# Router of a two-layer mixture-of-experts step with its weights stationary in four column groups

## The chip, the cores and the metric

The kernel runs on one core of a Trainium2 chip. The metric is the device time of one execution in microseconds. Matrix work is done by TensorE (PE), which writes to PSUM; VectorE (DVE), ScalarE (ACT) and GpSimd (POOL) do the rest; SyncE (SP) issues most of the DMAs. Each engine runs its own instructions in order, and they wait for each other through semaphores.

## The reference

One step of a diffusion backbone with two layers over 128 context and 256 latent tokens of width 1024, all in float32. What matters here is the end of the attention half of a layer and the router:

```python
y = jnp.einsum('blm,md->bld', jnp.concatenate([o_na, o_sc, o_da], axis=-1), w_out)
x = _post_norm(x, gate1 * y, ln1_g, ln1_b)           # layer_norm(ALPHA * x + gate1 * y) * g + b
h = _layer_norm(x) * (1 + scale2) + shift2
x = _post_norm(x, gate2 * _moe(h, ...), ln2_g, ln2_b)

def _moe(h, w_router, b_router, w1, w3, w2):
    scores = jax.nn.sigmoid(jnp.einsum('bld,de->ble', h, w_router).astype(jnp.float32))   # 16 experts
    ...
```

The best of four groups of experts and its top two experts are chosen from these scores, and the tokens are gathered expert by expert.

## The kernel before

The 384 tokens are three tiles (`t` = 0, 1, 2) of 128 rows. A Python loop over two layers (`Fori` over `L`) holds every engine's program, written out by hand, so each engine's order of work is the order of the calls in its block.

PSUM is shared out ahead of time by `psum_plan` (L125): five slots, A, B and C of two banks each (banks 0, 2 and 4 on), D (bank 6) and E (bank 7). A product has a slot and a turn in it. `claim` (L316) waits until the product that had the slot's turn before has been read, `produced` (L320) says that a product is there, `await_product` (L323) waits for that, `read_out` (L327) gives the slot back and `await_read` (L330) waits for that.

The stretch of the change, in order, per layer:

- `out_proj` (L615) on TensorE multiplies the mixed heads of a tile with the four items of the output weights, 256 columns at a time, into a slot of two banks ("y" 0, 1, 2 in A, B, C). For tile 2 it tells VectorE after half of the columns (`y_half`).
- VectorE makes from it the residual, the first norm, the second norm and the modulation (`first_residual`, `first_gain`, `modulate`, L1385 to L1419), and so `h2` of the tile. The order (L1421 to L1432) is tile 0, tile 1 without its modulation, the first half of tile 2's residual (`last_residual(0)`), `modulate(1)`, `last_residual(1)`, `first_gain(2)`, `modulate(2)`. `h2_ready` counts the tiles.
- In layer 0 only, TensorE does half of the next layer's first modulation, `first_mods(..., 0)` (L846), into bank 6, after a claim of "index", which has slot D; the other half, `first_mods(..., 1)` (L855), comes after the router.
- The router on TensorE goes tile by tile (L847 to L853): `router_T` (L639) transposes the eight 128x128 chunks of `h2` into two banks; ScalarE copies them to `hT` in one instruction (`h2T_out`, L1067) and issues the store of `h2` to `h2_d`; `router` (L644) multiplies each chunk, as the stationary operand, with 16 columns of the router's weights `routw`, so the logits come out with the tokens on the partitions; ScalarE takes their exponential (`logit_exps`, L1075). A float32 matmul is two instructions of TensorE, a transpose one.
- VectorE then makes scores, ranks, counts and the tables of blocks (from L1455 on). `maskb` goes to TensorE for the places of the tokens (`place`, L863). `lead_ready` and later semaphores start the loads of expert weights on SP (L418 on) and the gathers of tokens from `h2_d` on GpSimd.

Of the kernel before, what the change touches and what calls it, by code (L numbers as in the profile page):

```python
# [38 lines left out]
E = 16  # L39
# [121 lines left out]
def hybrid_step_kernel(nc, walls, experts_in, x_in, cond_in, cache_in, bias_in, conv_in, lam_in, lamc_in, gain_in,  # L161
# [7 lines left out]
    with ExitStack() as ctx:  # L169
# [24 lines left out]
        ln_b = sb("ln_b", [P, 2, D])  # L194
        wide = sb("wide", [P, 1280])
        mrow = sb("mrow", [P, 4, 256])
# [8 lines left out]
        gain = sb("gain", [P, P])  # L205
        routw = sb("routw", [P, KC, E])
        broute = sb("broute", [P, E])
# [5 lines left out]
        condv = head[:, 512:528].rearrange("p (c k) -> p c k", c=2)  # L213
        conds = head[:, 528:560].rearrange("p (a c k) -> p a c k", a=2, c=2)
        mrow1 = head[:, 0:512].rearrange("p (v n) -> p v n", v=2)
        sq = wide[:, 768:1152].rearrange("p (t d) -> p t d", t=TILES)
# [73 lines left out]
        y_half = sem("y_half")  # L290
        h2_ready, h2_stored = sem("h2_ready"), sem("h2_stored")
        mask_ready, sel_ready, sidx_ready = sem("mask_ready"), sem("sel_ready"), sem("sidx_ready")
        who_ready, table_ready, from_ready = sem("who_ready"), sem("table_ready"), sem("from_ready")
# [87 lines left out]
        def _(sp):  # L381
# [7 lines left out]
            with sp.Fori(0, DEPTH) as L:  # L389
# [70 lines left out]
        def _(pe):  # L460
# [154 lines left out]
            def out_proj(L, t):  # L615
# [7 lines left out]
                for n in range(4):  # L623
                    w = item(L, W_OUT0 + n).rearrange("p (k n) -> p k n", k=KC)
                    for k in range(KC):
                        ins = pe.matmul(y[:, 256 * n:256 * n + 256], mix[:, k, t * P:(t + 1) * P], w[:, k, :],  # L626
                                        start=(k == 0), stop=(k == KC - 1), skip_group_check=True)
# [176 lines left out]
            with pe.Fori(0, DEPTH) as L:  # L804
# [42 lines left out]
                router_T(L, 0)  # L847
                pe.wait_ge(router_in_s, 48)
                router(L, 0)
# [6 lines left out]

                pe.wait_ge(constb_ready, 3)
                pe.wait_ge(mask_ready, L + 1)
# [52 lines left out]
        def _(act):  # L911
# [54 lines left out]
            with act.Fori(0, DEPTH) as L:  # L966
# [100 lines left out]
                def h2T_out(t):  # L1067
                    name = ("h2T", t)
# [6 lines left out]
                def logit_exps(t):  # L1075

                    name = ("logit", t)
                    await_product(act, L, name)
# [102 lines left out]
        def _(dve):  # L1181
# [81 lines left out]
            dve.tensor_copy(constb[:, 2 * P:3 * P], wide[:, P:2 * P]).then_inc(constb_ready, 1)  # L1263
            dve.wait_ge(constb_ready, 3)

            with dve.Fori(0, DEPTH) as L:
# [126 lines left out]

                def last_residual(half_n):

                    name, t = ("y", 2), 2
                    if half_n == 0:
# [3 lines left out]
                    c = slice(512 * half_n, 512 * half_n + 512)  # L1401
                    ins = tt(wide[:, c], bank(name, 2)[:, half_n, :], gate_b[:, 1, c], ALU.mult)
                    if half_n == 0:
                        link(ins)
# [3 lines left out]
                    link(stt(x[:, t, c], x[:, t, c], ALPHA, wide[:, c], ALU.mult, ALU.add))  # L1408
                    link(dve.bn_stats(stats[:, (3 + 2 * t) % 3, half_n, :], x[:, t, c]))
                    if half_n == 1:  # L1410
                        variance(3 + 2 * t)

# [16 lines left out]
                modulate(1)  # L1429
                last_residual(1)  # L1430
                first_gain(2)
                modulate(2)  # L1432
# [209 lines left out]
        def _(pool):  # L1642
# [36 lines left out]
            pool.dma_start(wide[:, 0:2 * P], const_in[:, N_KEPT:N_CONST]).then_inc(router_in_s, 16)  # L1679
            pool.dma_start(routw[:, :, :], router_in).then_inc(router_in_s, 16)  # L1680
            pool.dma_start(broute[:, :], brouter_in.partition_broadcast(P)).then_inc(router_in_s, 16)
# [221 lines left out]
```

## Time and profile before

| | us |
|---|---|
| median of 3 runs | 941.71 |
| lowest, highest | 937.28, 941.95 |
| profiled execution | 941.68 |
| its span, first to last instruction | 940.0 |

Busy shares of the span: TensorE 82%, its weight loads 54%, VectorE 34%, ScalarE 23%, GpSimd 11%. The mean granted clock of TensorE is 0.909 of 2.4 GHz. The profile is of one execution: its groups of instructions give a mean duration, its timeline and its chain of waits give dates in microseconds from the start of the span. In the chain each piece is followed back to what released it; a start there is when the piece before let it go, which can be later than its own first instruction.

### The profile page before, as it was taken

The numbers are of one execution on the slowest core, as the hardware profiler recorded it, in microseconds if no ns is written. First come the engines' busy times: TensorE is split into PE (matmuls) and PEld (weight loads), VectorE is DVE, ScalarE is ACT, GpSimd is POOL, SyncE is SP. The second block draws the span as 40 slices with busy tenths as digits, with TensorE's granted clock in tenths as the row PEclk, the third lists the DMA queues.
The fourth block names the chain that finished last, engine by engine and source line by source line (L and its number), as shares of the span: only waits on it lengthen the run. The fifth ranks groups of instructions, "written<-read, shape, count | busy, mean of one in ns | idle before, by whom it ended". The sixth has DMA issues, their size and how long they took to land.

```text
span 940.0 us, 13466 instructions
## 1 busy us (share of the span) xinstructions
PE 771.2 (82%) x4094; PEld 503.7 (54%) x4095; DVE 316.9 (34%) x737; ACT 214.3 (23%) x496; POOL 105.7 (11%) x160
## 2 busy tenths in 40 slices
PE   4899999877987799999329999988799578899900
PEld 1685555545875654545128655555488565445500
DVE  1202203553685410101083131245628660001137
ACT  0320111554000122222124001045500102222220
POOL 0410100000010111113243000000000001001020
PEclk8699999999986799999859999989999579999965
DMA  9983395597064799899384423329520479983251
GB/s 377 409 269 130 143 398 233 215 366 313 1 227 189 298 415 427 320 423 371 102 346 162 180 89 107 125 75 377 204 90 1 158 279 419 423 334 134 90 157 67
DMA packets 37747, 221.83 MB, mean 236 GB/s; under 512 B 4688, under 2 KB 5280, under 8 KB 20784
## 3 DMA queue, kind: packets, MB, share of 16 engines
q1 hardware_dynamic: 18288, 154.24, 41.2%
q0 software_dynamic: 12064, 49.37, 14.3%
q10 hardware_dynamic: 7328, 17.38, 5.1%
q8 instruction: 35, 0.57, 0.2%
q14 instruction: 32, 0.26, 0.1%
HBM read 193.65 MB, written 27.33 MB: 235 GB/s over the span
## 4 chain that ended last, share of the span: by engine, by line
PE 70%; DVE 10%; DMA 7%; issue 6%; ACT 3%; POOL 1%; ACTq 1%; SPq 1%; DVEq 0%; POOLq 0%
PE psum L543 20%; PE psum L681 8%; PE psum L626 7%; PE psum L540 7%; PE psum L690 6%; PE psum L707 4%; DMA big<-in_experts 3%; PE psum L494 3%; PE psum L478 3%; PE psum L718 3%; PE psum L659 2%; DMA big<-in_weights 2%; PE psum L648 2%; PE psum L672 1%; PE psum L562 1%
## 5 line engine op out<-in xcount | busy, mean ns | idle before, releaser
L543 PE MATMUL psum<-big 128*128 128x384 f32 x576 | 186.8, 486 | 0.0
L543 PEld LDWEIGHTS psum<-big 128*128 128x128 f32 x576 | 109.1, 190 | 74.8
L1607 DVE SCALAR_TENSOR_TENSOR shared<-shared,psum 128x256 f32<-128x256 f32 x28 | 11.8, 422 | 233.3 <-ACT shared L1109 233.3
L626 PE MATMUL psum<-big 128*128 128x256 f32 x384 | 83.4, 379 | 1.6 <-ACT big L1042 1.6
L626 PEld LDWEIGHTS psum<-big 128*128 128x128 f32 x384 | 72.8, 190 | 11.8 <-issue 2.0
L690 PE MATMUL psum<-big,shared 128*64 128x256 f32 x576 | 71.7, 405 | 3.7 <-ACT shared L1098 2.2
L681 PE MATMUL psum<-big,shared 128*128 128x512 f32 x160 | 72.3, 606 | 0.5 <-issue 0.2
L540 PE MATMUL psum<-big 128*128 128x256 f32 x288 | 67.8, 398 | 1.2 <-ACT big L925 1.2
L540 PEld LDWEIGHTS psum<-big 128*128 128x128 f32 x288 | 57.5, 201 | 10.4 <-ACT big L925 2.0
L690 PEld LDWEIGHTS psum<-big,shared 128*64 128x64 f32 x576 | 44.7, 146 | 26.3 <-issue 8.8
L478 PE MATMUL psum<-const,big 128*128 128x128 f32 x104 | 20.4, 321 | 41.1 <-ACT big L918 28.8
L681 PEld LDWEIGHTS psum<-big,shared 128*128 128x128 f32 x160 | 30.2, 194 | 36.0 <-issue 36.0
L478 PEld LDWEIGHTS psum<-const,big 128*128 128x128 f32 x104 | 14.1, 174 | 54.5 <-issue 34.1
L1319 DVE TENSOR_REDUCE mxs<-psum 128x2 f32<-128x768 f32 (+1 forms) x36 | 28.0, 778 | 42.5 <-PE psum L562 41.8
L718 PE MATMUL psum<-big,shared 128*64 128x512 f32 x144 | 34.8, 603 | 4.2 <-ACT shared L1122 4.2
L1006 ACT ACTIVATE big<-psum,mxs 128x384 f32<-128x384 f32 (+1 forms) x72 | 35.9, 506 | 7.6 <-PE psum L478 2.8
L948 ACT ACTIVATE shared<-psum 128x384 f32<-128x384 f32 x24 | 11.8, 491 | 110.8 <-PE psum L543 110.8
L1279 DVE TENSOR_TENSOR wide<-shared,const 128x256 f32<-128x256 f32 x16 | 6.8, 425 | 88.7 <-ACT shared L946 61.9
L707 PE MATMUL psum<-big,shared 128*128 128x512 f32 x80 | 36.0, 592 | 0.0
L506 PE MATMUL psum<-big,condT 128*32 128x256 f32 x256 | 21.6, 490 | 15.6 <-DMA big<-in_weights 8.1
L1109 ACT ACTIVATE shared<-psum 128x256 f32<-128x256 f32 x28 | 10.8, 385 | 93.7 <-PE psum L681 51.7
L672 PE MATMUL psum<-v_sb,shared 128*128 128x128 f32 x96 | 23.9, 420 | 9.8 <-DVE v_sb L1529 9.8
(246 smaller groups left out, 916.0 us busy)
## 6 DMA issues: line engine op xcount, KB each, us to landing
big<-in_weights SPq DMA_DIRECT2D x80, 1024.0 KB, 7.0
big<-in_experts SPq DMA_DIRECT2D x22, 2048.0 KB, 16.1
big<-in_experts SPq DMA_DIRECT2D x22, 1024.0 KB, 13.2
moe_rows<-ln_b POOLq DMA_DIRECT2D x3, 3584.0 KB, 26.5
moe_rows<-shared ACTq DMA_DIRECT2D x10, 512.0 KB, 4.9
moe_rows<-shared ACTq DMA_DIRECT2D x36, 128.0 KB, 7.1
ln_b<-in_ln POOLq DMA_DIRECT2D x4, 1024.0 KB, 6.5
gate_b<-mod_rows POOLq DMA_DIRECT2D x4, 1024.0 KB, 7.3
```

What stands on the lines that cost most here:

```text
L478: ins = pe.transpose(out[:, k * P:(k + 1) * P], src(k), ident)
L494: ins = pe.matmul(out[32 * g:32 * g + 32, :], condT[:, k, :], w[n][:, k, :], start=(k == 0), stop=(k == KC - 1), skip_group_check=True)
L540: ins = pe.matmul(bank(name)[:, 0:256], hT[:, k, part * P:(part + 1) * P], w[piece][:, k, :], start=(k == 0), stop=(k == KC - 1))
L543: ins = pe.matmul(bank(name)[:, 0:T], w[piece][:, k, part * P:(part + 1) * P], hT[:, k, :], start=(k == 0), stop=(k == KC - 1))
L626: ins = pe.matmul(y[:, 256 * n:256 * n + 256], mix[:, k, t * P:(t + 1) * P], w[:, k, :], start=(k == 0), stop=(k == KC - 1), skip_group_ch ...
L672: ins = pe.matmul(psA[:, k * P:(k + 1) * P], h2[:, t, :].rearrange("p (a k) -> p a k", k=KC)[:, :, k], lead_eq[:, t, :], start=(t == 0), s ...
L681: ins = pe.matmul(psD, xT[:, k * P:(k + 1) * P], w[:, 2 * DE * k:2 * DE * k + 2 * DE], start=(k == 0), stop=(k == KC - 1))
L690: ins = pe.matmul(psD[HALF * j:HALF * j + HALF, 0:DE], xT[:, k * P:k * P + HALF], w[:, 2 * DE * k + DE * j:2 * DE * k + DE * j + DE], star ...
L707: ins = pe.matmul(psC[:, 512 * n:512 * n + 512], hidT[:, k * P:(k + 1) * P], w[:, UP + D * k + 512 * n:UP + D * k + 512 * n + 512], start= ...
L718: ins = pe.matmul(psC[HALF * n:HALF * n + HALF, 0:512], hidT[:, HALF * k:HALF * k + HALF], w[:, UP + D * k + 512 * n:UP + D * k + 512 * n ...
L1006: ins = act.activation(probs[:, i % 3, m, 0:nk], src, ACT.Exp, bias=mxs[:, i % 3, m:m + 1], accum_out=rsum[:, i % 3, m:m + 1])
L1319: ins = dve.tensor_reduce(mxs[:, i % 3, :], bank(name, 2)[:, :, 0:nk], AX.X, ALU.max, negate=True)
```

## The change

The router is turned round. The router's weights become the stationary operand, 32 columns at a time (16 of the chunk and 16 of the next, whose results are not used), each chunk in one of four groups of 32 columns of the array; the tokens stream past. Chunks 0 to 3 and 4 to 7 are added in place, which leaves four partial sums of the transposed logits on partitions 32g to 32g + 15. ScalarE copies these to `logitT`, and one more matmul with `logitT` stationary and a 0/1 matrix `fold` of 128x16 adds the four groups and turns the result back. `routw` gets 16 columns of zeros at its end; `fold` is made by VectorE at the start.

Transposes and copies of a tile go by halves of four chunks, each in one bank ("h2T", t, part). The store of `h2` moves from ScalarE's queue to SP's.

The output projection of tile 2 is handed over in pieces of 512, 256 and 256 columns. The last piece gets a bank of its own, "ylast" in slot D. VectorE's `last_residual` has three parts, with three sets of statistics.

```diff
@@ psum_plan
     jobs += [(("y", t), "ABC"[t]) for t in range(TILES)]
+    jobs.append(("ylast", "D"))
     for t in range(TILES):
-        jobs += [(("h2T", t), "ABC"[t]), (("logit", t), "E")]
+        jobs += [(("h2T", t, 0), "ABC"[2 * t % 3]), (("h2T", t, 1), "ABC"[(2 * t + 1) % 3]),
+                 (("logitT", t), "E"), (("logit", t), "E")]
     jobs.append(("place", "E"))
     jobs.append(("index", "D"))
@@ SP, after the fills of the ring
+                for t in range(TILES):
+                    sp.wait_ge(h2_ready, 3 * L + t + 1)
+                    sp.dma_start(h2_d[t * P:(t + 1) * P, :], h2[:, t, :]).then_inc(h2_stored, 16)
@@ out_proj
+                    out = y[:, 256 * n:256 * n + 256]
+                    if t == 2 and n == 3:
+                        claim(pe, L, "ylast")
+                        out = bank("ylast")[:, 0:256]
...
-                    elif t == 2 and n < 3:
+                    elif t == 2 and n == 2:
+                        produced(ins, name)
+                        unreleased[0] = 1
+                    elif t == 2 and n == 0:
                         ins.then_inc(ring_free, 1)
-                produced(ins, name)
+                produced(ins, "ylast" if t == 2 else name)
@@ router_T, router
-                claim(pe, L, ("h2T", t))
-                transposes(("h2T", t), KC, lambda k: h2[:, t, :].rearrange("p (a k) -> p a k", k=KC)[:, :, k])
+                for part in range(2):
+                    claim(pe, L, ("h2T", t, part))
+                    transposes(("h2T", t, part), KC // 2,
+                               lambda k: h2[:, t, :].rearrange("p (a k) -> p a k", k=KC)[:, :, part * (KC // 2) + k])
...
-                await_read(pe, L, ("h2T", t))
+                claim(pe, L, ("logitT", t))
+                for part in range(2):
+                    await_read(pe, L, ("h2T", t, part))
+                    for g in range(4):
+                        k = part * 4 + g
+                        ins = pe.matmul(bank(("logitT", t))[32 * g:32 * g + 32, 0:P], routw[:, k * E:k * E + 2 * E],
+                                        hT[:, k, t * P:(t + 1) * P], start=(part == 0), stop=(part == 1),
+                                        skip_group_check=True)
+                produced(ins, ("logitT", t))
+                pe.wait_ge(logitT_ready, 3 * L + t + 1)
                 claim(pe, L, ("logit", t))
-                for k in range(KC):
-                    ins = pe.matmul(bank(("logit", t))[:, 0:E], hT[:, k, t * P:(t + 1) * P], routw[:, k, :],
-                                    start=(k == 0), stop=(k == KC - 1))
-                produced(ins, ("logit", t))
+                produced(pe.matmul(bank(("logit", t))[:, 0:E], logitT, fold[:, :], start=True, stop=True), ("logit", t))
@@ TensorE's order
                 router_T(L, 0)
-                pe.wait_ge(router_in_s, 48)
+                pe.wait_ge(constb_ready, 5)
...
-                pe.wait_ge(constb_ready, 3)
@@ ScalarE
+                    for part in range(2):
+                        name = ("h2T", t, part)
+                        await_product(act, L, name)
+                        read_out(act.activation(hT[:, 4 * part:4 * part + 4, t * P:(t + 1) * P],
+                                                bank(name).rearrange("p (b q) -> p b q", q=P), copy), name)
...
+                    name = ("logitT", t)
                     await_product(act, L, name)
-                    read_out(act.activation(hT[:, :, t * P:(t + 1) * P],
-                                            bank(name, 2).rearrange("p a (b q) -> p (a b) q", q=P), copy), name)
-                    act.wait_ge(h2_ready, 3 * L + t + 1)
-                    act.dma_start(h2_d[t * P:(t + 1) * P, :], h2[:, t, :]).then_inc(h2_stored, 16)
+                    act.activation(logitT, bank(name)[:, 0:P], copy).then_inc(logitT_ready, 1)
+                    act.wait_ge(logitT_ready, 3 * L + t + 1)
+                    act.sem_inc(free[plan[name][0]], 1)
                     name = ("logit", t)
@@ VectorE, before the layers
+            dve.memset(routw[:, KC * E:KC * E + E], 0.0).then_inc(constb_ready, 1)
+            dve.tensor_reduce(fold[:, :], ident.rearrange("p (g e) -> p e g", g=4)[:, 0:E, :], AX.X, ALU.add)\
+                .then_inc(constb_ready, 1)
@@ VectorE, last_residual(part), called with 0, then modulate(1), then 1 and 2
+                    name, t = "ylast" if part == 2 else ("y", 2), 2
...
+                    c = (slice(0, 512), slice(512, 768), slice(768, D))[part]
+                    src = (bank(("y", 2)), psum[:, SLOT_BANK["C"] + 1, 0:256], bank("ylast")[:, 0:256])[part]
+                    ins = tt(wide[:, c], src, gate_b[:, 1, c], ALU.mult)
...
                     link(stt(x[:, t, c], x[:, t, c], ALPHA, wide[:, c], ALU.mult, ALU.add))
+                    thirds = stats[:, 1:3, :, :].rearrange("p a b s -> p (a b) s")
+                    link(dve.bn_stats(thirds[:, part, :], x[:, t, c]))
+                    if part == 2:
+                        link(dve.bn_aggr(mv[:, 1, :], thirds[:, 0:3, :].rearrange("p a s -> p (a s)")))
+                        ts(lnv[:, 1, 0:1], mv[:, 1, 1:2], EPS, None, ALU.add).then_inc(stats_ready, 1)
```

## Rows read from the trace of the kernel before

**Rows 1.** Page of the profile, part 4: the chain that ended last, by engine.

```profile
PE 70%; DVE 10%; DMA 7%; issue 6%; ACT 3%; POOL 1%; ACTq 1%; SPq 1%; DVEq 0%; POOLq 0%
```

**Rows 2.** Chain of waits in layer 0: start us, us, engine, tile, line.

```profile
269.51 3.66 PE psum L506 x64
273.18 1.11 PE psum L478 x8
...
275.38 2.23 PE psum L648 x16
277.62 1.80 PE psum L478 x8
...
284.18 1.80 PE psum L478 x8
...
286.01 1.03 ACT big L1070
...
287.16 3.60 PE psum L648 x16
```

**Rows 3.** Chain of waits in layer 1.

```profile
711.91 1.24 DVE wide L1388
...
724.45 1.30 DVE shared L1377
...
726.35 1.17 PE psum L478 x8
...
736.84 1.80 PE psum L478 x8
```

**Rows 4.** Timeline of layer 0: start us, us, engine, line, operation [idle before].

```profile
269.14 0.69 DVE L1402 TENSOR_TENSOR wide<-psum,gate_b 128x512 f32<-128x512 f32 x1
...
277.77 1.28 DVE L1377 SCALAR_TENSOR_TENSOR shared<-shared,lnv,big 128x1024 f32<-128x1024 f32 x1
...
290.68 5.26 PE L506 MATMUL psum<-big,condT 128*32 128x256 f32 x64
...
296.27 0.19 DVE L1471 CAST maskb<-rt 128x48 bf16<-128x48 f32 x1
...
269.18 0.33 SPq L401 DMA_DIRECT2D big<-in_weights  x1
```

**Rows 5.** Timeline of layer 1.

```profile
725.73 0.69 DVE L1402 TENSOR_TENSOR wide<-psum,gate_b 128x512 f32<-128x512 f32 x1
...
734.35 1.28 DVE L1377 SCALAR_TENSOR_TENSOR shared<-shared,lnv,big 128x1024 f32<-128x1024 f32 x1
...
736.68 1.95 PE L478 MATMUL psum<-const,shared 128*128 128x128 f32 x8
...
752.04 0.34 SPq L412 DMA_DIRECT2D big<-in_experts  x1
```

**Rows 6.** Groups by form: line, operation, shapes, count | busy us, mean ns.

```profile
L1122 ACT ACTIVATE shared<-psum 128x512 f32<-128x512 f32 x18 | 10.8, 597 | 20.6 <-issue 20.6
...
L1018 ACT ACTIVATE big<-psum 128x128 f32<-128x128 f32 x8 | 2.2, 276 | 4.8 <-PE psum L478 4.8
...
L1215 DVE TENSOR_TENSOR mrow<-psum,mrow 128x256 f32<-128x256 f32 x6 | 2.5, 425 | 16.3 <-PE psum L494 16.3
```

**Rows 7.** Timeline of TensorE: the projection of layer 0, one modulation vector.

```profile
227.43 41.68 PE L626 MATMUL psum<-big 128*128 128x256 f32 x192 [0.78 <-ACT big L1042]
...
173.07 3.66 PE L494 MATMUL psum<-big,condT 128*32 128x256 f32 x64
```

**Rows 8.** Busy time by stretch: from:to, us, engines, then PEclk, DMA share, GB/s.

```profile
269.10:273.10 4.00, 3.59 (x65) 2.05 (x64) 3.79 (x8) 0.00 (x0) 0.54 (x1) 1.00 0.83 320
277.40:284.00 6.60, 5.41 (x26) 5.01 (x26) 1.84 (x4) 1.21 (x2) 1.31 (x2) 0.50 0.51 200
```

**Rows 9.** Timeline: the first up-projection of each layer.

```profile
315.36 3.67 PE L690 MATMUL psum<-big,shared 128*64 128x256 f32 x32 [1.11 <-ACT shared L1098]
...
768.00 5.36 PE L690 MATMUL psum<-big,shared 128*64 128x256 f32 x32 [1.11 <-ACT shared L1098]
```

More of the change, by code:

```diff
@@ L194, in hybrid_step_kernel @@
         ln_b = sb("ln_b", [P, 2, D])
-        wide = sb("wide", [P, 1280])
+        wide = sb("wide", [P, 1152])
         mrow = sb("mrow", [P, 4, 256])
@@ L205, in hybrid_step_kernel @@
         gain = sb("gain", [P, P])
-        routw = sb("routw", [P, KC, E])
+        routw = sb("routw", [P, KC * E + E])
+        fold = sb("fold", [P, E])
         broute = sb("broute", [P, E])
@@ L214, in hybrid_step_kernel @@
         conds = head[:, 528:560].rearrange("p (a c k) -> p a c k", a=2, c=2)
+        logitT = head[:, 640:768]
         mrow1 = head[:, 0:512].rearrange("p (v n) -> p v n", v=2)
@@ L291, in hybrid_step_kernel @@
         h2_ready, h2_stored = sem("h2_ready"), sem("h2_stored")
+        logitT_ready = sem("logitT_ready")
         mask_ready, sel_ready, sidx_ready = sem("mask_ready"), sem("sel_ready"), sem("sidx_ready")
@@ L624, in out_proj @@
                     w = item(L, W_OUT0 + n).rearrange("p (k n) -> p k n", k=KC)
+                    out = y[:, 256 * n:256 * n + 256]
+                    if t == 2 and n == 3:
+                        claim(pe, L, "ylast")
+                        out = bank("ylast")[:, 0:256]
                     for k in range(KC):
-                        ins = pe.matmul(y[:, 256 * n:256 * n + 256], mix[:, k, t * P:(t + 1) * P], w[:, k, :],
+                        ins = pe.matmul(out, mix[:, k, t * P:(t + 1) * P], w[:, k, :],
                                         start=(k == 0), stop=(k == KC - 1), skip_group_check=True)
@@ L1067, in h2T_out, with logit_exps @@
                 def h2T_out(t):
-                    name = ("h2T", t)
-                    await_product(act, L, name)
-                    read_out(act.activation(hT[:, :, t * P:(t + 1) * P],
-                                            bank(name, 2).rearrange("p a (b q) -> p (a b) q", q=P), copy), name)
-                    act.wait_ge(h2_ready, 3 * L + t + 1)
-                    act.dma_start(h2_d[t * P:(t + 1) * P, :], h2[:, t, :]).then_inc(h2_stored, 16)
-                def logit_exps(t):
+                    for part in range(2):
[3 more added lines that the diff above has]
+                                                bank(name).rearrange("p (b q) -> p b q", q=P), copy), name)
+                def logit_exps(t):
+                    name = ("logitT", t)
+                    await_product(act, L, name)
+                    act.activation(logitT, bank(name)[:, 0:P], copy).then_inc(logitT_ready, 1)
+                    act.wait_ge(logitT_ready, 3 * L + t + 1)
+                    act.sem_inc(free[plan[name][0]], 1)
                     name = ("logit", t)
@@ L1263, in _ @@
             dve.tensor_copy(constb[:, 2 * P:3 * P], wide[:, P:2 * P]).then_inc(constb_ready, 1)
-            dve.wait_ge(constb_ready, 3)
+            dve.memset(routw[:, KC * E:KC * E + E], 0.0).then_inc(constb_ready, 1)
+            dve.tensor_reduce(fold[:, :], ident.rearrange("p (g e) -> p e g", g=4)[:, 0:E, :], AX.X, ALU.add)\
+                .then_inc(constb_ready, 1)
+            dve.wait_ge(constb_ready, 5)
             with dve.Fori(0, DEPTH) as L:
@@ L1392, in first_residual, with last_residual @@
                     norm_stats(L, 3 + 2 * t, x[:, t, :])
-                def last_residual(half_n):
-                    name, t = ("y", 2), 2
-                    if half_n == 0:
+                def last_residual(part):
+                    name, t = "ylast" if part == 2 else ("y", 2), 2
+                    if part == 0:
                         dve.wait_ge(y_half, L + 1)
@@ L1400, in last_residual @@
                         await_product(dve, L, name)
-                    c = slice(512 * half_n, 512 * half_n + 512)
-                    ins = tt(wide[:, c], bank(name, 2)[:, half_n, :], gate_b[:, 1, c], ALU.mult)
-                    if half_n == 0:
+                    c = (slice(0, 512), slice(512, 768), slice(768, D))[part]
+                    src = (bank(("y", 2)), psum[:, SLOT_BANK["C"] + 1, 0:256], bank("ylast")[:, 0:256])[part]
+                    ins = tt(wide[:, c], src, gate_b[:, 1, c], ALU.mult)
+                    if part == 0:
                         link(ins)
@@ L1408, in last_residual @@
                     link(stt(x[:, t, c], x[:, t, c], ALPHA, wide[:, c], ALU.mult, ALU.add))
-                    link(dve.bn_stats(stats[:, (3 + 2 * t) % 3, half_n, :], x[:, t, c]))
-                    if half_n == 1:
-                        variance(3 + 2 * t)
+                    thirds = stats[:, 1:3, :, :].rearrange("p a b s -> p (a b) s")
[3 more added lines that the diff above has]
+                        ts(lnv[:, 1, 0:1], mv[:, 1, 1:2], EPS, None, ALU.add).then_inc(stats_ready, 1)
                 def first_gain(t):
@@ L1430, in _ @@
                 last_residual(1)
+                last_residual(2)
                 first_gain(2)
@@ L1679, in _ @@
             pool.dma_start(wide[:, 0:2 * P], const_in[:, N_KEPT:N_CONST]).then_inc(router_in_s, 16)
-            pool.dma_start(routw[:, :, :], router_in).then_inc(router_in_s, 16)
+            pool.dma_start(routw[:, 0:KC * E], router_in.rearrange("p k e -> p (k e)")).then_inc(router_in_s, 16)
             pool.dma_start(broute[:, :], brouter_in.partition_broadcast(P)).then_inc(router_in_s, 16)
```

## The prediction, made before the changed kernel was run

> **What bounds the kernel now.** I read the chain of work that ended last first. TensorE has 70% of it, so the kernel is one long dependent chain and not a matter of bandwidth [rows 1]. The change touches two stretches of that chain, one per layer, from the last tile's output projection to the last router logits.
>
> In layer 0 the whole stretch is one unbroken line through TensorE and ScalarE [rows 2]: the modulation matmuls `first_mods(0)` from 269.51, then for each tile eight transposes, one 1.03 us copy, sixteen logit matmul instructions. Tile 0 takes 4.44 us from its transposes to those of tile 1 (273.18 to 277.62), tiles 1 and 2 take 6.56 and 6.58 (277.62 to 284.18, 284.18 to 290.76). Nothing overlaps: the copy of a tile stands alone between its transposes and its logits, and TensorE waits for it.
>
> In layer 1 the chain comes from VectorE [rows 3]: it leaves TensorE at 711.91 (residual of tile 1) and runs through norms and modulation to the end of `modulate(1)` at 725.75. From 726.35 on it is the router again. But here VectorE is close behind: the last tile's `h2` is ready at 734.35 + 1.28 = 735.63 [rows 5], and tile 2's transposes start at 736.68 [rows 5]. Whatever the router gains on tiles 0 and 1 in layer 1 is cut off by that.
>
> The granted clock of the router: 1.00 (2.4 GHz) until `first_mods(0)` is done, 0.50 (1.2 GHz) in tile 1 and from there on [rows 8]. So tile 0 is priced at the full clock, the later ones at half.
>
> Every load after the router (expert weights, gathers) is issued after something the router decides, so I see no fixed point later on that would swallow a shift. The durations are of one execution of 941.68 us (span 940.0 and 1.7 around it); the median of the runs shown is 941.71, so no correction is needed.
>
> **The router of one tile, half clock.** Times from the start of the transposes. Eight transposes take 1.95 [rows 5] and are some 0.225 apart (1.80 for eight on the chain [rows 2]; the rest is pipe), so the first four are out at 1.1. A 128x512 copy costs 0.60 [rows 6] against 1.03 for 128x1024, so copy 0 ends at 1.7, under the second transposes; copy 1 runs from 1.97 to 2.57. The first four column-group matmuls run under copy 1 and cost nothing while they are shorter than it. The second four wait for copy 1. Their price is not in the trace at this width. The nearest rows: one f32 matmul of 256 columns at the full clock is 41.68 / 96 = 0.434, and 32 of them in four column groups take 3.66, against 32 x 0.434 = 13.9 in a row, so four groups run 3.8 times as fast [rows 7]. One of 128 columns at half clock is as long as one of 256 at the full clock: 4 x 0.434 / 3.8 = 0.46 if the groups overlap, 1.74 if they don't. I take 0.46, since those rows have the same shape of groups. With 0.1 to start (from the end of ScalarE's copy, 286.01 + 1.03, to L648 at 287.16 it is 0.12 [rows 2]) and 0.3 of pipe, the product is there at 3.4.
>
> Then the new part: a 128x128 copy, 0.28 [rows 6], the wait on `logitT_ready` (0.12 as above), and the fold. The fold is one f32 matmul with a 128-wide stationary operand, two instructions of the kind of which sixteen take 3.60 [rows 2], 0.22 each, so 0.45 at least; with some pipe behind the second I take 0.6, and 0.8 at most. It ends at 4.45. Before, it was 6.58 on the chain plus 0.16, by which the chain dates the transposes later than they start (736.84 and 736.68 [rows 3, 5]), so 6.74: 2.3 saved on the last tile. The next tile's transposes may begin some 0.45 into the fold, at 4.3, against 6.56: 2.26 saved. TensorE's queue behind the new wait holds only the fold and the next tile's transposes; ScalarE's holds the exponential.
>
> **At full clock** the same steps give 0.65 and 1.2 for the transposes (eight are 1.11 on the chain [rows 2]), copies that follow each other to 1.9, half of 0.46 and 0.3 of pipe for the second matmuls, 0.3 for the copy, and a next tile at about 3.2: 1.2 saved against 4.44.
>
> The Trainium skill, "TensorE: Matmul & The Clock Gate", Part 3 ("Packing small matmuls"), gives three column groups 2.38 times the speed, less than their count; scaled to four that is 3.2, an estimate. By it the second matmuls would take 0.54 in place of 0.46 and the sum would be some 0.4 us worse; the trace's 3.8 decides.
>
> **The last tile's projection in pieces.** One half of 512 becomes two of 256. This piece of VectorE's work starts when `modulate(1)` ends, not when the product comes: in layer 1 at 725.73, in layer 0 at 269.14, where the projection ends at 227.43 + 41.68 = 269.11 [rows 4, 5, 7]. So an earlier product of columns 512 to 768 has nothing to start. Three operations of 512, 0.69 each, become six of 256, 0.42 each [rows 5, 6], plus about 0.04 between them: 2.2 becomes 2.75, so the last `h2` is 0.55 later. (No row has statistics over 256; from below 0.35, half of 0.69, from above 0.69; I take the 0.42 of the other 256-wide forms.)
>
> **The bank of the last piece.** `ylast` is put in slot D, and the next claim of slot D is "index", which in layer 0 stands ahead of `first_mods(0)`. So that now waits until VectorE has read the last piece: 269.15, then three operations (1.35), then the first of the next (0.45), then a semaphore, 271.0 in place of 269.51. That is 1.5 us lost on the path in layer 0 alone (layer 1 doesn't run `first_mods`). Behind it on TensorE is everything up to the router.
>
> **The moved stores.** Three DMA issues leave ScalarE's queue, where they were started beside its copies: nothing gained. On SP they stand after the next layer's weight fills, the last issued at 269.18 [rows 4], and ahead of the wait for `lead_ready`, behind which SP's expert loads are queued. The last `h2` is ready at 735.63, the first expert load goes out at 752.04 [rows 5]: 16 us of cover, and nothing lost. The fold matrix, the padding and the larger `constb_ready` are set before layer 0 reaches the router: nothing.
>
> **Sums.** Layer 0: tiles 1.2 + 2.26 + 2.3 = 5.8, less 1.5 for the bank, 4.3. Tile 2's `h2` (277.77 + 1.28 + 0.55 = 279.6 [rows 4]) comes before its start at about 282. What is late next is `first_mods(1)`: 5.26 of TensorE at a clock that rose only half way, against VectorE's mask at 296.46, which is 0.5 after it [rows 4]. At half clock throughout it would take twice 3.66 less overlap, about 6.8, and be up to 0.9 late; I take 0.2. Layer 0: 4.1.
> Layer 1: tile 2 cannot start before 735.63 + 0.55 = 736.2, 0.45 earlier than now; with 2.3 for the tile itself, 2.7. (Without the pieces it would be 0.55 more.)
> 941.7 less 6.8 is 934.9; I say 935.0.
>
> **The rivals.**
> The clock falls in layer 0 (17%). TensorE now idles from 269.1 to 271.0 just ahead of `first_mods(0)`, where it idled 0.4. In layer 1 an idle stretch of 1.1 us was followed by half clock, and L690 then took 5.36 where in layer 0 it took 3.67 [rows 9]. If that happens here, `first_mods(0)` pays up to 3.1 more and tile 0 1.1; a fall ahead of L690 in layer 0 adds 1.7. Sum 934.9 + 5.9 = 940.8, no change that can be told. Against it: 1.9 us lies between two dense stretches. The Trainium skill, "TensorE: Matmul & The Clock Gate", Part 1, says that the low rate is the default and that only activity lifts it; by that rule this is the case to fear, and [rows 8] agrees.
> One layer's gain does not reach the end (12%). For: layer 1 is tight against VectorE's last `h2`, and later waits for expert loads. Against: those loads are all issued after the router. Without layer 1's 2.7: 937.6.
> The groups run one after another, so the change doesn't do what it says (6%). Then the first four matmuls take 1.74 from 1.95 and hold the second four until 3.7, these take 1.74: a tile at half clock is as long as before, tile 0 gains 0.2. What is left is the bank's 1.5 and about 0.3 in layer 1, where tile 2 starts near 737: 941.7 + 1.6 = 943.3, slower. It decides from a speed-up below about 1.2; the 3.8 of [rows 7] speaks against it.
> Something not seen, slower: 3%.
>
> **How the numbers follow.** The forecast, 62%, has its own range of 932.5 to 938.5: below, the clock stays up for tile 1 and rises earlier in `first_mods(1)` (2.4); above, tile 0 at half clock, `first_mods(1)` late by 0.9 and L690 slow (3.6). Taking in the clock's rival, 932 to 940.5 should hold 8 in 10. About 0.5%, 4.7 us, is what a measurement of this kernel can tell from no change: faster by more (under 937.0) 0.62, within 0.34, slower 0.04.
>
> **What would show it.** In the changed trace: the column-group matmuls of a tile within 0.5 us per four; tiles 1 and 2 4.3 to 4.5 us apart; `first_mods(0)` of layer 0 starting near 271.0 with VectorE as what it waited for; the last `h2` 0.55 later in both layers; tile 2 of layer 1 starting at about 736.2 behind VectorE. Tiles still over 6 us apart, or `first_mods(0)` at 5 us or more, would make it wrong.

## The result: 1.2% faster, more than the range held

The changed kernel takes 931.28 us, the median of 6 runs (927.78 to 932.30); the kernel before 941.83 (937.28 to 942.93). The ratio is 0.9884, with a 95% interval of 0.9857 to 0.9911. Forecast were 935.0 and a range of 932.0 to 940.5: the direction was right, but the gain was 10.5 us and not 6.8. The executions of one kernel lie 4.5 to 5.7 us apart here. Two traces of the changed kernel, this one and one taken later, differ by 2.3 us in span and by 0.01 in each of the two stretches measured below, so single terms are read from stretches of a trace and not from whole times.

The profiled execution took 932.30 us, its span 930.6.

Timeline of the changed kernel in layer 0 (start us, us, engine, line, operation, idle before and what ended it; compare [rows 2, 4]). L639 is the projection, L1434 the reading of the last piece, L515 `first_mods`, L487 the transposes, L669 the column-group matmuls, L675 the fold:

```profile
228.03 41.68 PE L639 MATMUL psum<-big 128*128 128x256 f32 x192 [0.78 <-ACT big L1066]
...
271.04 0.42 DVE L1434 TENSOR_TENSOR wide<-psum,gate_b 128x256 f32<-128x256 f32 x1
...
271.60 3.66 PE L515 MATMUL psum<-big,condT 128*32 128x256 f32 x64 [1.89 <-DVE wide L1434]
...
275.19 1.16 PE L487 MATMUL psum<-const,shared 128*128 128x128 f32 x8
...
276.59 0.91 PE L669 MATMUL psum<-big,routw 128*32 128x128 f32 x16 [0.24 <-ACT big L1095]
...
278.21 1.12 PE L487 MATMUL psum<-const,shared 128*128 128x128 f32 x8
...
281.20 1.12 PE L487 MATMUL psum<-const,shared 128*128 128x128 f32 x8
...
283.94 0.39 PE L675 MATMUL psum<-fold,head 128*128 128x16 f32 x2 [0.47 <-ACTq L1104]
...
284.26 3.66 PE L515 MATMUL psum<-big,condT 128*32 128x256 f32 x64
```

The projection ends at 228.03 + 41.68 = 269.71. `first_mods(0)` starts 1.89 later, behind VectorE's reading of the last piece. Then the tiles start 3.02 and 2.99 apart, where they were 4.44 and 6.56 [rows 2]; tile 2 is through its fold 3.13 after its transposes began. And `first_mods(1)` takes 3.66 in place of 5.26 [rows 4].

Busy time by stretch, tile by tile and then `first_mods(1)` (columns as in [rows 8], the third number from the end is the granted clock):

```profile
275.20:278.20 3.00, 2.23 (x30) 1.50 (x27) 2.71 (x6) 1.36 (x3) 0.55 (x1) 1.00 0.89 354
278.20:281.20 3.00, 2.19 (x29) 1.53 (x28) 2.16 (x4) 1.55 (x4) 0.26 (x1) 1.00 0.10 40
281.20:284.20 3.00, 2.22 (x28) 1.50 (x27) 0.00 (x0) 1.55 (x4) 1.05 (x2) 1.00 0.92 328
284.20:288.00 3.80, 3.73 (x66) 2.01 (x65) 3.07 (x11) 0.19 (x2) 0.00 (x0) 1.00 1.00 371
```

The clock is 1.00 (2.4 GHz) in all three tiles and in `first_mods(1)`. Before, it was 0.50 (1.2 GHz) from tile 1 on [rows 8]. That is the surprise.

Layer 1 of the changed kernel (compare [rows 5]; L1434 is the first of the new pieces, L1408 the end of `modulate`):

```profile
676.59 41.68 PE L639 MATMUL psum<-big 128*128 128x256 f32 x192 [0.78 <-ACT big L1066]
...
718.23 0.42 DVE L1434 TENSOR_TENSOR wide<-psum,gate_b 128x256 f32<-128x256 f32 x1
...
724.70 0.39 PE L675 MATMUL psum<-fold,head 128*128 128x16 f32 x2 [0.47 <-ACTq L1104]
...
727.46 1.28 DVE L1408 SCALAR_TENSOR_TENSOR shared<-shared,lnv,big 128x1024 f32<-128x1024 f32 x1
...
728.80 1.97 PE L487 MATMUL psum<-const,shared 128*128 128x128 f32 x8 [3.71 <-DVE shared L1408]
...
732.58 0.61 PE L675 MATMUL psum<-fold,head 128*128 128x16 f32 x2 [0.47 <-ACTq L1104]
```

Here TensorE is done with tile 1 at 725.1, waits 3.71 us for the last `h2` (727.46 + 1.28), and tile 2 takes 732.58 + 0.61 - 728.80 = 4.39. In that stretch the clock is 0.50:

```profile
728.80:733.20 4.40, 3.81 (x26) 2.47 (x26) 0.16 (x2) 1.47 (x3) 1.29 (x2) 0.50 0.78 285
```

For layer 1 of the kernel before, the timeline has the projection and the last logit matmuls at:

```profile
684.01 41.68 PE L626 MATMUL psum<-big 128*128 128x256 f32 x192 [0.81 <-ACT big L1042]
...
739.81 3.59 PE L648 MATMUL psum<-routw,big 128*128 128x16 f32 x16 [1.19 <-ACT big L1070]
```

From the end of the projection to the end of the last logit matmul:

| us | before | changed | gain |
|---|---|---|---|
| layer 0 | 290.76 - 269.11 = 21.65 | 284.33 - 269.71 = 14.62 | 7.0 |
| layer 1 | 743.40 - 725.69 = 17.71 | 733.19 - 718.27 = 14.92 | 2.8 |

Together 9.8, and the spans differ by 9.4, so nearly all of the gain lies in these two stretches. Forecast were 4.1 and 2.7. Layer 1 came out in size; layer 0 gave 2.9 more.

### The profile page after: what moved, and what is told of

Same layout as the page of the kernel before. It is cut to its first block, busy times and chain, and to the rows that moved or that the text cites. A ratio compares the mean times of both kernels' runs of the same rounds, so it can differ in the third digit from the quotient of the medians.

```text
span 930.6 us, 13549 instructions
## 1 busy us (share of the span) xinstructions
PE 758.6 (82%) x4106; PEld 488.4 (52%) x4107; DVE 317.8 (34%) x745; ACT 216.4 (23%) x508; POOL 106.6 (11%) x160
## 4 chain that ended last, share of the span: by engine, by line
PE 67%; DVE 13%; issue 7%; DMA 6%; ACT 2%; POOL 2%; ACTq 1%; SPq 1%; DVEq 0%; POOLq 0%
PE psum L552 20%; PE psum L706 8%; PE psum L549 7%; PE psum L639 6%; PE psum L715 6%; PE psum L732 4%; DMA big<-in_experts 3%; PE psum L503 3%; PE psum L743 3%; PE psum L487 3%; PE psum L684 2%; DMA big<-in_weights 2%; PE psum L697 1%; POOL shared L1814 1%; PE psum L571 1%
## 5 line engine op out<-in xcount | busy, mean ns | idle before, releaser
L639 PE MATMUL psum<-big 128*128 128x256 f32 x384 | 83.4, 379 | 1.6 <-ACT big L1066 1.6
L639 PEld LDWEIGHTS psum<-big 128*128 128x128 f32 x384 | 72.8, 190 | 11.8 <-issue 2.0
L487 PE MATMUL psum<-const,big 128*128 128x128 f32 x104 | 20.5, 322 | 41.0 <-ACT big L942 28.7
L487 PEld LDWEIGHTS psum<-const,big 128*128 128x128 f32 x104 | 14.1, 174 | 54.3 <-issue 35.1
L515 PE MATMUL psum<-big,condT 128*32 128x256 f32 x256 | 20.5, 470 | 16.8 <-DMA big<-in_weights 7.6
```

Of the source, the lines that this page charges most:

```text
L487: ins = pe.transpose(out[:, k * P:(k + 1) * P], src(k), ident)
L639: ins = pe.matmul(out, mix[:, k, t * P:(t + 1) * P], w[:, k, :], start=(k == 0), stop=(k == KC - 1), skip_group_check=True)
```

## The experiments

The question is what kept the clock up in layer 0, and whether the other terms hold. Theory: the clock follows what TensorE does in the router; both its idle stretches behind the copies and its 16-column matmuls let it fall, and the new order shortens the first and does without the second, but for the fold. Rivals: the router is only over sooner than the clock falls; or one of the two alone does it.

**The old matmuls in the new halves**

```diff
-                        ins = pe.matmul(bank(("logitT", t))[32 * g:32 * g + 32, 0:P], routw[:, k * E:k * E + 2 * E], ...
+                        ins = pe.matmul(bank(("logit", t))[:, 0:E], hT[:, k, t * P:(t + 1) * P], routw[:, k * E:k * E + E], ...
```

> The changed kernel with its halves, pieces and stores, but with the logit matmuls of the kernel before (chunk stationary, 16 weight columns streamed, eight per tile; no transposed logits, no fold). Theory: it is the form of the new matmuls (128 columns streamed in four groups) that kept the clock at 2.4 GHz in layer 0. Then here the clock falls in layer 0 during tile 0 or 1, tiles 1 and 2 take about 5.4 us each at 1.2 GHz (the four first matmuls, 1.8, are longer than the copy that covers them), and the kernel takes 937 to 939. Rival: the clock stayed up only because halves made the tiles shorter, or by luck of timing. Then the clock stays at 1.00 in tiles 1 and 2, they take 3.0 us each, and the kernel takes 931 to 932.

Measured: 936.47 us (933.03 to 937.15), ratio to the kernel before 0.9952 [0.9933, 0.9971], half a microsecond under the 937 to 939 put down for the theory. By stretch, tiles 0, 1 and 2 of layer 0, and then two parts of tile 1:

```profile
271.70:275.00 3.30, 3.06 (x29) 2.81 (x25) 3.01 (x6) 1.09 (x2) 0.54 (x1) 1.00 0.84 334
275.00:278.80 3.80, 3.47 (x26) 3.31 (x26) 1.94 (x4) 1.27 (x3) 1.28 (x2) 0.83 0.33 130
278.80:284.20 5.40, 5.40 (x29) 5.13 (x33) 0.00 (x0) 1.38 (x3) 0.03 (x1) 0.50 0.96 320
...
276.40:277.50 1.10, 1.08 (x10) 1.10 (x10) 0.58 (x3) 0.37 (x1) 0.00 (x0) 1.00 0.00 0
277.50:278.80 1.30, 1.30 (x8) 1.30 (x8) 0.00 (x0) 0.00 (x0) 1.28 (x2) 0.50 0.94 378
```

The logit matmuls of tile 1 in TensorE's timeline:

```profile
276.42 2.58 PE L669 MATMUL psum<-routw,big 128*128 128x16 f32 x16 [0.33 <-ACT big L1091]
```

The clock falls within tile 1; the tiles take 3.2, 3.9 and about 5.4. So halves alone, which shorten the idle stretch behind the copy to 0.24 us in tile 0 and 0.33 in tile 1, don't hold it. The fall comes at about 277.5, in the middle of tile 1's 16-column matmuls, with TensorE busy on both sides of it. So in this trace it did not take an idle stretch of a microsecond: transposes and 16-column matmuls were enough.

**The new matmuls with one copy**

```diff
-        jobs += [(("h2T", t, 0), "ABC"[2 * t % 3]), (("h2T", t, 1), "ABC"[(2 * t + 1) % 3]),
+        jobs += [(("h2T", t), "ABC"[t]),
...
```

> The changed kernel with the eight transposes of a tile into two banks and one 128x1024 copy, as before; column groups, fold, pieces and stores as changed. Theory, that the halves hide half of the copy: at the full clock a tile takes 3.5 us in place of 3.0 (copy 1.03 after all transposes, then both rounds of matmuls), so 1.4 more in layer 0, and about 0.45 more in layer 1: 933.1. Rival, that the column groups bring everything: tiles of 3.0 us and 931.3.

Measured: 937.63 us (937.20 to 938.29), ratio 0.9967 [0.9947, 0.9988]: 6.3 more than the changed kernel (in another sitting), where the hidden copy was priced at 1.8. By stretch, `first_mods(0)` and the three tiles:

```profile
271.40:276.70 5.30, 5.30 (x65) 2.80 (x65) 4.93 (x8) 0.00 (x0) 0.54 (x1) 0.68 0.94 328
276.70:280.30 3.60, 2.01 (x30) 1.56 (x27) 3.37 (x7) 1.30 (x2) 0.55 (x1) 1.00 0.20 80
280.30:284.20 3.90, 2.33 (x28) 1.73 (x28) 0.00 (x0) 1.49 (x3) 1.31 (x2) 0.83 0.81 302
284.20:289.40 5.20, 3.53 (x27) 2.71 (x27) 0.00 (x0) 1.49 (x3) 0.00 (x0) 0.50 0.69 277
```

The first tile, at 1.00, takes 3.6, where 3.5 was priced. Then the clock falls, and tile 2 takes over 5. In this execution `first_mods(0)` ran partly at half clock as well, which is 1.7 us of the difference; but that is not what brought the later tiles down, since the next run starts in the same way and holds the clock. So the column groups alone don't hold the clock either: with 1.1 us idle per tile it fell, and both parts of the change are needed. Each of these readings of the clock is from one traced execution. The column-group matmuls of the first tile in TensorE's timeline, all eight in one line:

```profile
278.95 0.64 PE L667 MATMUL psum<-big,routw 128*32 128x128 f32 x16 [1.11 <-ACT big L1092]
```

They stand 1.11 behind the copy and take 0.64.

**The router twice over**

```diff
-    for t in range(TILES):
-        jobs += [(("h2T", t, 0), ...
+    for n in range(2 * TILES):                 # tile t = n // 2
+        jobs += [(("h2T", n, 0), ...
```

> The changed kernel with each tile's router (transposes, copies, matmuls, fold, exponential) done twice over, six tiles in a row per layer. Theory, that the new matmuls keep the clock up: it stays at 1.00 through all six tiles of layer 0, each 3.0 us, so 9.0 more there; in layer 1 about 3.5 more, since TensorE no longer idles ahead of tile 2, which is then at 1.00; in all about 944. Rival, that the router was merely over before the clock fell: it falls within the six tiles of layer 0, the later ones take 4.3 to 4.5 us, and the kernel takes 947 or more.

Measured: 944.46 us, one execution. `first_mods(0)`, then six tiles in two stretches of three:

```profile
271.30:276.60 5.30, 5.26 (x64) 2.81 (x64) 4.93 (x8) 0.00 (x0) 0.54 (x1) 0.68 0.93 311
276.60:285.60 9.00, 6.65 (x82) 4.52 (x79) 3.40 (x7) 4.45 (x11) 1.85 (x3) 1.00 0.59 219
285.60:294.60 9.00, 6.65 (x80) 4.54 (x79) 0.00 (x0) 4.64 (x12) 0.00 (x0) 1.00 0.35 112
```

Eighteen microseconds of the new router, all at 1.00, with a tile every 3.0 us. The rival that the router is merely over in time falls. It even came out of a `first_mods(0)` that was partly at half clock (0.68 in the first row).

**Idle ahead of the router**

```diff
+                pe.wait_ge(h2_ready, 3 * L + 3)
                 router_T(L, 0)
```

> The changed kernel with TensorE waiting for all three h2 tiles before the first transposes, so that it idles 5 us in layer 0 and 10 us in layer 1 and meets the router at 1.2 GHz. Theory: the prediction's price of a tile at half clock was right and only the clock assumed was wrong: tiles at 0.50 are 4.3 us apart and the last takes 4.45; with half clock throughout about 948. Rival: the price was wrong too, and tiles at 0.50 take 3.0 to 3.5 us: about 942. Open in both: whether the router itself brings the clock back to 1.00, which would give about 944.

Measured: 947.93 us, one execution, as the theory had it. Timeline of TensorE in layer 0:

```profile
279.28 1.97 PE L487 MATMUL psum<-const,shared 128*128 128x128 f32 x8 [5.05 <-DVE shared L1409]
...
283.50 1.95 PE L487 MATMUL psum<-const,shared 128*128 128x128 f32 x8
...
287.70 1.95 PE L487 MATMUL psum<-const,shared 128*128 128x128 f32 x8
...
291.46 0.60 PE L675 MATMUL psum<-fold,head 128*128 128x16 f32 x2 [0.47 <-ACTq L1105]
```

And the windows view over the three tiles:

```profile
279.20:291.90 12.70, 10.90 (x78) 7.20 (x78) 0.17 (x2) 4.78 (x11) 1.31 (x2) 0.50 0.58 208
```

At 0.50 the tiles are 4.22 and 4.20 apart, the last takes 4.4 (291.46 + 0.60 - 287.70): the prediction's 4.3 and 4.45 were right for that clock. And the new router, met at half clock, doesn't lift it within three tiles.

**Filling the idle stretch in the kernel before**

```diff
+            def keep_busy(n):
+                for _ in range(n):
+                    pe.matmul(psum[:, 6, 256:512], const[:, 0:P], const[:, 2 * P:4 * P], start=True, stop=True,
+                              skip_group_check=True)
...
             def router(L, t):
+                keep_busy(2)
                 await_read(pe, L, ("h2T", t))
                 claim(pe, L, ("logit", t))
```

> The kernel before, with two matmuls of 256 columns (results not used) put under the copy of each tile, 0.87 of the 1.1 us in which TensorE idled. Theory: idle stretches and the 16-column matmuls together let the clock fall; with the idle filled it stays at 1.00 at least in tile 1, and tiles take 4.4 us in place of 6.6: up to 4.3 less in layer 0 and 3.2 in layer 1, about 934 if in all of them. Rival: the 16-column matmuls alone let it fall, tiles 1 and 2 stay at 6.6, and the time is that of the kernel before.

Measured: 930.03 us (926.72 to 934.97), ratio 0.9865 [0.9828, 0.9902]. Timeline of TensorE in layer 0 (L626 the projection, L478 transposes, L641 the filler, L654 the old logit matmuls):

```profile
224.77 41.68 PE L626 MATMUL psum<-big 128*128 128x256 f32 x192 [0.78 <-ACT big L1048]
...
270.45 1.16 PE L478 MATMUL psum<-const,shared 128*128 128x128 f32 x8
271.44 1.03 PE L641 MATMUL psum<-const 128*128 128x256 f32 x4
...
274.53 1.12 PE L478 MATMUL psum<-const,shared 128*128 128x128 f32 x8
...
278.64 1.12 PE L478 MATMUL psum<-const,shared 128*128 128x128 f32 x8
...
280.95 1.95 PE L654 MATMUL psum<-routw,big 128*128 128x16 f32 x16 [0.32 <-ACT big L1076]
```

Busy time in the stretch of the three tiles:

```profile
270.40:282.80 12.40, 11.51 (x88) 10.11 (x84) 5.85 (x10) 3.44 (x5) 1.85 (x3) 1.00 0.59 207
```

Two matmuls per tile whose results nobody reads, in time in which TensorE stood still, and in layer 0 the old router stays at 1.00: tiles 4.08 and 4.11 apart, the last done 282.90 - 266.45 = 16.45 after the projection, against 21.65: 5.2 us of layer 0 without any change of the router. In layer 1 tiles 0 and 1 are at 1.00 too; tile 2 comes behind a wait of 1.00 us for its `h2`, and its logits run at 0.50. That stretch is 733.30 - 717.36 = 15.94, against 17.71. The whole kernel is level with the changed one.

This shows what the clock is worth by itself. It does not show that idle time was what brought it down. The filler leaves 0.25 to 0.32 us idle behind the copy, as much as the halves left beside the same 16-column matmuls in the first run, and there the clock fell. What differs is that the filler adds wide matmuls (256 columns). Whether it acts by filling the time or by being wide was not separated.

**The last projection in halves again**

```diff
-    jobs.append(("ylast", "D"))
...
-                last_residual(2)
```

(with `out_proj` and `last_residual` of the kernel before)

> The changed kernel with the last tile's projection in two halves of 512 as before (no last piece in a bank of its own). Theory, by the terms of the prediction: first_mods(0) of layer 0 starts 0.4 us after the projection in place of 1.9, so 1.5 less there; the last h2 is 0.55 earlier in both layers, which counts in layer 1; in all 2.0 less than the changed kernel, about 929.3. Rival: the pieces cost nothing, or the wait that they bring is covered, and the time is that of the changed kernel within 0.5 us.

> The changed kernel with the projection of the last tile in two halves of 512, once more. By the theory 2.0 less than the changed kernel in the same sitting, by the rival the same within 0.5 us.

> The changed kernel once more, beside the version with the projection in halves on the same chip. Expected: 931 us, and tiles of layer 0 3.0 us apart. In executions in which first_mods(0) of layer 0 runs at half clock the time is some 1.7 more.

Measured: 928.53 us (920.43 to 931.58, ratio 0.9852 [0.9818, 0.9886]) and, in one sitting, 929.04 (0.9855 [0.9833, 0.9878]) against 931.42 for the changed kernel (0.9889 [0.9862, 0.9915]). 2.4 less, with intervals that overlap; the trace shows where. TensorE in layer 0 of the second of these (L634 the projection, L514 `first_mods`, L667 the fold):

```profile
227.32 41.68 PE L634 MATMUL psum<-big 128*128 128x256 f32 x192 [0.78 <-ACT big L1058]
269.40 3.66 PE L514 MATMUL psum<-big,condT 128*32 128x256 f32 x64 [0.41 <-issue]
...
281.79 0.39 PE L667 MATMUL psum<-fold,head 128*128 128x16 f32 x2 [0.47 <-ACTq L1096]
```

And in layer 1:

```profile
675.53 41.68 PE L634 MATMUL psum<-big 128*128 128x256 f32 x192 [0.78 <-ACT big L1058]
...
731.00 0.60 PE L667 MATMUL psum<-fold,head 128*128 128x16 f32 x2 [0.47 <-ACTq L1096]
```

`first_mods(0)` starts 0.40 after the projection in place of 1.89; the last logit matmul of layer 0 ends 282.18 - 269.00 = 13.18 after it (14.62 with the pieces), that of layer 1 731.60 - 717.21 = 14.39 (14.92). That is 1.4 and 0.5, as forecast. So by the traces the pieces are a loss. The router with the projection in halves has the lowest median of its sitting, but the whole times alone don't tell it from the changed kernel.

**The pieces alone, on the kernel before**

```diff
+    jobs.append(("ylast", "D"))
...
+                last_residual(2)
```

> The kernel before with only the pieces of 512, 256 and 256 and the bank of the last one; router, copies and stores as before. Theory: first_mods(0) of layer 0 starts 1.9 us after the projection in place of 0.4, which is 1.5 lost; in layer 1 tile 2 was bound by TensorE, so the later h2 is covered: about 1.5 over the kernel before. Rival: the idle TensorE drops to half clock as well, and first_mods(0) takes 5 us or more: 3 to 6 over the kernel before.

Measured: 944.03 us (939.67 to 951.08), ratio 1.0053 [1.0022, 1.0083]: slower, by 3.8 between the medians (940.25 for the kernel before in that sitting), and 2 to 8 us by the interval. TensorE in layer 0 of one execution, of 940.98 us:

```profile
271.56 5.35 PE L507 MATMUL psum<-big,condT 128*32 128x256 f32 x64 [1.98 <-DVE wide L1411]
```

The wait of 1.98 is there, and in this execution `first_mods(0)` then takes 5.35 and not 3.66. It is the fall of the clock that the first rival of the prediction described, but it comes behind the idle stretch and not in it: the clock is 1.00 through the wait and until about 272.9, then 0.50, and 1.00 again ahead of tile 0. So its price is 1.7 and not 3.1. In this trace the stretches from the projection to the last logits are 23.80 and 18.36, so 2.2 and 0.7 longer than in the kernel before: the 3.2 lost ahead of the router in layer 0 is partly made up, as the clock then falls later, at the start of tile 1's logits. The execution is one of the shorter of ten, so what makes the longest of them 951.08 is not shown. The slow `first_mods(0)` stands in three of the eight traces with the last piece in slot D (this one, the router twice over, the single copy); in the other five, two of the changed kernel among them, it takes 3.66 behind the same wait. What decides between the two stays open.

**The last piece in another bank**

```diff
-    jobs.append(("ylast", "D"))
+    jobs.append(("ylast", "E"))
```

> The changed kernel with the last piece in slot E (bank 7) in place of slot D, so that first_mods(0) of layer 0 need not wait for it. Theory, that the claim of slot D costs 1.5 us in layer 0: first_mods(0) starts 0.4 us after the projection; tile 2 of layer 0 then waits for its h2, which is still late by 0.55, so about 1.0 of the 1.5 is gained, and nothing in layer 1: 930.3. Rival: the wait had another cause, and first_mods(0) starts 1.9 us after the projection as it does now.

Measured: 930.22 us (928.84 to 932.32), ratio 0.9885 [0.9867, 0.9903]: that of the changed kernel. TensorE in layer 0:

```profile
269.12 3.66 PE L515 MATMUL psum<-big,condT 128*32 128x256 f32 x64 [0.41 <-issue]
...
279.59 1.75 PE L487 MATMUL psum<-const,shared 128*128 128x128 f32 x8 [0.71 <-DVE shared L1408]
...
283.15 0.61 PE L675 MATMUL psum<-fold,head 128*128 128x16 f32 x2 [0.47 <-ACTq L1104]
```

`first_mods(0)` starts 0.40 after the projection, so the claim of slot D was the cause of that wait. But then tile 2 waits 0.71 for its `h2`, so that it starts 3.85 behind tile 1 and not 2.99, and it takes 283.15 + 0.61 - 279.59 = 4.17 in place of 3.13, as the clock falls there (0.55 over the tile). The later start and the clock, 0.9 and 1.0, more than use up the 1.5: from the projection to the last logits it is 15.04, against 14.62.

**The stores on ScalarE again**

```diff
+                    act.wait_ge(h2_ready, 3 * L + t + 1)
+                    act.dma_start(h2_d[t * P:(t + 1) * P, :], h2[:, t, :]).then_inc(h2_stored, 16)
```

> The changed kernel with the three stores of h2 issued by ScalarE again, after each tile's copies. Theory: the stores were covered on ScalarE and are covered on SP, so the time is that of the changed kernel within 0.7 us, about 931.3, and tiles of layer 0 stay 3.0 us apart. Rival: ScalarE is now on the path of every tile, an issue of 0.3 us ahead of the copy of the logits holds it, and layer 0 takes up to 1.0 more, 932.5.

Measured: 928.92 us (926.63 to 930.17), ratio 0.9862 [0.9835, 0.9888]. Its median is 2.4 below the changed kernel's, yet the stretches are the same: tiles 3.0 apart in layer 0, 14.6 from the projection's end to the last logits there and 14.9 in layer 1. The move costs and brings nothing where it acts. The kernel before was 1.6 lower in this sitting as well (940.25 against 941.83), and the intervals of the ratios overlap; the 0.8 that is left has no place in these stretches and stays unexplained.

**Filling the idle stretch of layer 1**

```diff
+                with pe.If(L > 0):
+                    keep_busy(7)
                 router_T(L, 2)
```

(seven matmuls of 256 columns whose results are not used, in the version with the projection in halves)

> The version with the projection in halves, and in layer 1 seven matmuls of 256 columns into an unused part of a bank (results not used) after tile 1 of the router, where TensorE idles 3.2 us before the last h2. Theory: that idle stretch is why tile 2 of layer 1 runs at half clock; with 3.0 us of matmuls in it the clock stays at 1.00, tile 2 takes 3.4 us to its exponential in place of 4.4, and the kernel 1.0 less than with the halves alone. Rival: the clock falls there for another reason, and tile 2 still takes 4.4; the time is the same.

Measured: 929.75 us (926.44 to 930.91), ratio 0.9856 [0.9835, 0.9878]. TensorE in layer 1 (L649 is the filler):

```profile
726.42 3.27 PE L649 MATMUL psum<-const 128*128 128x256 f32 x14
729.78 1.16 PE L486 MATMUL psum<-const,shared 128*128 128x128 f32 x8
...
732.57 0.39 PE L672 MATMUL psum<-fold,head 128*128 128x16 f32 x2 [0.47 <-ACTq L1103]
```

The clock stays at 1.00, and tile 2 takes 732.57 + 0.39 - 729.78 = 3.18 in place of 4.39, so here the wait, with nothing in it, is what let the clock fall. The 1.2 gained there isn't seen in the whole time, which varies by more. Some of it is lost again in layer 0, where tile 2 now starts 3.38 behind tile 1 and not 2.99; the test `L > 0` ahead of it would explain that.

## Why the prediction missed

- **Wrong: the clock of the later tiles.** "So tile 0 is priced at the full clock, the later ones at half." It took the clock of tiles 1 and 2 from the rows of the old router [rows 8] and gave it to the new one. The runs show that the clock followed what TensorE did there, and not the place: the new matmuls with short gaps held it, and with either half of the change taken back it fell. Tile 1 came to 2.99 and not 4.3, tile 2 to 3.13 and not 4.45, `first_mods(1)` to 3.66, so its term of 0.2 is gone. In the sum for layer 0, tiles of 1.4 + 3.6 + 3.6 = 8.6 stand in place of 5.8, less 1.5: 7.1 for 4.1, and 7.0 were measured. A fall of the clock was weighed as a rival; that it might stay up through tile 2 was in none. The range named tile 1 and `first_mods(1)` for its low end, which by the terms of the sum are worth 1.1 and 0.2 and not 2.4, and it ended 0.7 us too high. Of the 3.7 between 935.0 and 931.28, layer 0 is 2.9; the rest is within the spread of executions.
- **Right: the price of a tile at each clock.** 3.2 at the full clock came to 3.0; 4.3 and 4.45 at half clock to 4.2 and 4.4, in layer 1 of the changed kernel and in the run with the idle stretch.
- **Right: the two losses.** The bank of the last piece costs 1.89 - 0.41 = 1.48 (1.5 forecast), and undoing it gave it back. The pieces cost VectorE 0.6: from the first operation to the last `h2` it is 728.74 - 718.23 = 10.51, against 735.63 - 725.73 = 9.90 [rows 5].
- **Right in size, in part by luck: layer 1.** 2.8 for 2.7, and VectorE's last `h2` is what tile 2 waited for, as named. But tile 1 ran at 1.00 there too, which the late `h2` hid, and tile 2 was at half clock for a new reason: the faster tiles left TensorE idle for 3.71 us. With that time filled the tile takes 3.18. The price taken from the old router held because the other clock arose by another way.
- **The groups.** At half clock the second four matmuls were put at 0.46 and 0.3 of pipe, 0.76; in tile 2 of layer 1 they took 0.65 (731.46 to 732.11). In the run with one copy all eight column-group matmuls of a tile take 0.64 at the full clock, pipe included; one after another they would be 8 x 0.434 / 2 = 1.74, so 2.7 times. The Trainium skill, "TensorE: Matmul & The Clock Gate", Part 3, gives three column groups less than three times the speed. The trace agrees in that four gave less than four times; how much of the 0.64 is pipe is not shown, so the 3.8 of the long stream is neither confirmed nor refuted for so short a one.
- **The clock's rival.** It was a real risk: 1.7 in some executions. Its reading of [rows 9] was weak: both rows there have the same idle stretch of 1.11 us ahead, and only one is slow. And in [rows 8] the clock was 0.50 while TensorE was busy 5.41 of 6.60 us, so an idle stretch was not the only thing to look for.

The Trainium skill, "TensorE: Matmul & The Clock Gate", section "HAM oscillation — how this bites in real kernels", says that in its example the waits between short bursts of matmuls bring the clock back down each time, and advises to order the loop so that more work stands ahead of each wait. The waits of the example are for DMA and last 3 to 5 us. The traces agree in direction, with shorter waits: the column groups fell to 0.50 with 1.1 us idle behind each copy and stayed at 1.00 with 0.24 to 0.34. But waits are not all of it, since the old matmuls fell with 0.24 to 0.33 us idle too.

## What to carry to other kernels

Price a new stretch of TensorE work at both clocks, and ask of the change whether it removes idle time and thin matmuls, for here either of the two was enough to bring the lower clock; the clock read in the old trace is not a property of the place. Where TensorE stands still for a microsecond at a time beside a copy, try filling that time with wide matmuls that nobody reads before rewriting anything: here it brought 5.2 us in layer 0, where the rewrite brought 7.0. A new buffer taken from a shared bank brings the bank's next claimant along: look up who claims it next, and what is queued behind that claim.

## What was not expected of the hardware

Neither the new matmuls with a 1.1 us gap per tile nor the old ones with a 0.3 us gap held the clock through three tiles; the new ones with the short gap held it through six (18 us), and the old ones with wide matmuls in the gap held it through three, though 0.25 to 0.32 us of gap was left. At half clock the new router did not lift it in 12.7 us (0.50 throughout), while `first_mods(1)` of the kernel before, a dense stream met at 0.50, lifted it within its 5.26 us (0.69 over the stretch, 1.00 at its end).
